# A hybrid encoder layer on eight cores: weight stream reordered, opening in column groups, low halves of weights by VectorE at fixed places

## What was changed

It changes the following:

- The order of `STREAM`, with a table `ADA_OUT` of the points in the program at which each adaLN matrix is read. The slots follow from it: matrices 8 to 14 alternate over three slots, 15 to 19 come between pieces 6 and 10, 20 to 23 beside the attention keys and values. `SPLIT_AT` is one piece ahead up to the first gate, with exceptions.
- `low_split` is now 2048 for all pieces but `P_LR` (which needs none) and the first `P_UP` (POOL). POOL keeps that one and its seven level differences.
- DVE makes the low halves of pieces 2 to 17 at fixed places in its program: between adaLN rows, inside `hgrn_keys` and `gla_keys` while ACT or PE works, and inside `own_block`. The adaLN rows have fixed places too.
- The weights of GLA keys are loaded and split at the 1024 columns that they have (`width_of`).
- The opening: the sums of squares go to four groups of 32 columns, are added up by two more products, and the root is taken with a square root and a reciprocal in place of logarithm and exponential. The starters on ZERO go first. DVE scales chunk k+1 before it takes the low half of chunk k.
- `GT_AT`, the turn of the gate rows, moves from the first query piece to the first gate piece, and its store and its two loads from pieces 17 and 23 to 26 and 29.

The diff, cut to its core (gaps are marked by a line of three dots):

```diff
-STREAM += [("w", 2)] + [("ada", e) for e in range(11, 14)] + [("w", 3), ("ada", 14), ("ada", 15)]
-for _e in range(16, NADA):
-    STREAM += [("ada", _e), ("w", _e - 12)]
-STREAM += [("w", n) for n in range(NADA - 12, NP)]
+STREAM += [("w", 2)] + [("ada", e) for e in range(11, 15)] + [("w", n) for n in (3, 4, 5, 6)] + [("ada", 15), ("w", 7)]
+STREAM += [("ada", 16), ("ada", 17), ("w", 8), ("w", 9), ("ada", 18), ("w", 10), ("ada", 19)] + [("w", n) for n in range(11, 16)]
+STREAM += [("ada", 20), ("w", 16), ("ada", 21), ("w", 17), ("ada", 22), ("w", 18), ("w", 19), ("ada", 23)]
+STREAM += [("w", n) for n in range(20, NP)]
+ADA_OUT = {8: 1.1, 9: 1.2, 10: 1.3, 11: 1.4, 12: 1.5, 13: 1.6, 14: 1.7, 15: 6.9, 16: 7.2, 17: 7.3, 18: 8.9, 19: 9.9,
+           20: 15.1, 21: 16.1, 22: 16.8, 23: 17.5}
...
-        _ahead = 1 if _e[1] in (2, 3) else 2 if _e[1] < P_HQ[0] else 4 if _e[1] in P_OUT else 3
+        _ahead = {7: 2, 12: 2, 13: 3, 14: 3, 19: 2, 20: 2}.get(_e[1], 1) if _e[1] <= P_G[0] else 4 if _e[1] in P_OUT else 3
...
 def low_split(p):
-    if p < 2:
+    if p in (P_LR, P_UP[0]):
+        return 0
+    if p < P_NQ[0]:
         return COLS
-    if p < P_NQ[0] or p == P_UP[0]:
-        return 0
     if p in P_UP + P_DN:
         return COLS
-    return 896 if p in P_PR + P_OUT else 1280
+    return COLS
...
-MIDWAY = P_HGV[1:] + P_F[0:1] + [P_GV0, P_GV1]
+MIDWAY = P_HGV[1:] + P_F[0:1] + [P_GV0, P_GV1, P_NV[1]]
...
@@ PE
+            for to in BANK + [PV]:
+                pe.matmul(to[:, :], ONES, ZERO[:, :], start=True, stop=False)
             for k in range(KD):
+                g = slice(NLR * (k % 4), NLR * (k % 4) + NLR)
                 pe.wait_ge(sq_ready, k + 1)
                 for h in range(2):
-                    last = pe.matmul(PG[:, h * HALF:(h + 1) * HALF], ONES, SQ[k % 2][:, h * HALF:(h + 1) * HALF],
-                                     start=(k == 0), stop=(k == KD - 1))
+                    last = pe.matmul(PG[g, h * HALF:(h + 1) * HALF], ONES[:, 0:NLR], SQ[k % 2][:, h * HALF:(h + 1) * HALF],
+                                     start=(k < 4), stop=(k >= 4))
                 last.then_inc(sq_used, 1)
+            for h in range(2):
+                pe.wait_ge(sq_ready, KD + h + 1)
+                pe.matmul(PM[:, h * HALF:(h + 1) * HALF], ONES, RSTD[:, h * HALF:(h + 1) * HALF], start=True, stop=True
+                          ).then_inc(sq_used, 1)
             pe.wait_ge(c_ready, 1)
-            for to in BANK + [PV]:
-                pe.matmul(to[:, :], ONES, ZERO[:, :], start=True, stop=False)
-            for n in range(2):
-                modulation_sums(n)
-                modulation_columns(n)
+            modulation_sums(0)
+            modulation_sums(1)
+            modulation_columns(0)
+            modulation_columns(1)
@@ ACT
-            step(F(RSTD[:, :], PG[:, :], ACT.Ln, bias=EP[:, 0:1], scale=1.0 / D))
+            for h in range(2):
+                c = slice(h * HALF, (h + 1) * HALF)
+                F(RSTD[:, c], PG[:, c], ACT.Copy).then_inc(sq_ready, 1)
             act.sem_inc(pg_free, 1)
-            own(act, F(RSTD[:, :], RSTD[:, :], ACT.Exp, scale=-0.5), rstd1)
+            for h in range(2):
+                c = slice(h * HALF, (h + 1) * HALF)
+                act.wait_ge(sq_used, KD + h + 1)
+                F(RSTD[:, c], PM[:, c], ACT.Sqrt, bias=EP[:, 0:1], scale=1.0 / (NLR * D)).then_inc(rstd1, 1)
...
+                if p in (P_GV0, P_GV1):
+                    high_part(high)
+                    high += 1
@@ DVE
-            dve.wait_ge(rstd1, 1)
-            for k in range(KD):
+            for h in range(2):
+                c = slice(h * HALF, (h + 1) * HALF)
+                dve.wait_ge(rstd1, h + 1)
+                step(dve.reciprocal(RSTD[:, c], RSTD[:, c]))
+            def scaled_chunk(k):
+                if k not in ADA_PE:
+                    ada_rows(k)
                 modulation(k)
                 own(dve, stt(XT[:, k, :], XT[:, k, :], SCL[:, 0, k:k + 1], RSTD[:, :], ALU.mult, ALU.mult), xs_ready)
-                if k + 1 < KD and k + 1 not in ADA_PE:
-                    ada_rows(k + 1)
+            scaled_chunk(0)
+            for k in range(KD):
+                if k + 1 < KD:
+                    scaled_chunk(k + 1)
                 dve.wait_ge(h_hi, k + 1)
...
@@ hgrn_keys(h), gla_keys(pair), own_sums, own_block
+                low_part(dve, P_F[h + 1] if h < 3 else P_GK0)
+                low_part(dve, P_HQ[0] if pair else P_GK1)
+                low_part(dve, P_NK[0])
+                low_part(dve, P_NK[1])
+                    if l in (2, 4):
+                        low_part(dve, P_NV[l // 2 - 1])
+                    if l in (1, 3, 5):
+                        ada_rows(20 + l // 2)
@@ DVE, loop over the pieces
+                if p == P_HGV[1]:
+                    for e in range(8, 14):
+                        ada_rows(e)
+                    low_part(dve, P_F[0])
+                    ada_rows(14)
+                if p == P_GK0:
+                    low_part(dve, P_GV0)
+                    ada_rows(16)
+                    ada_rows(17)
+                if p == P_GK1:
+                    low_part(dve, P_GV1)
+                    ada_rows(19)
+                if p == P_NV[1]:
+                    ada_rows(23)
...
                     hgrn_logs()
+                    ada_rows(15)
                 if p == P_GV0:
                     gla_keys(0)
+                    ada_rows(18)
                 if p == P_GV1:
                     gla_keys(1)
+                    low_part(dve, P_HQ[1])
+                    low_part(dve, P_GQ)
```

More of the change, by code:

```diff
@@ L847, in _ @@
                             turn(f"kd{c}", [KB[:, n * P:(n + 1) * P] for n in OTHER])
+                if p == NQ_AT:
+                    pe.wait_ge(nqtok_ready, 2)
+                    turn("nq", [NQTOK[:, n * P:(n + 1) * P] for n in range(4)])
+                if NA_AT <= p < NA_AT + NA_STEPS:
+                    attend(p - NA_AT)
                 if p == GT_AT:
@@ L896, in high_part @@
                 k = slot_of(p)
[L897 removed]
+                width = width_of(p)
                 act.wait_ge(raw_ld[k], 16 * NTH_LOAD[("w", p)])
```

61 lines of the change are left out of this document (27 added, 34 removed).

## What the kernel has to compute

```
mod = silu(c) @ w_ada + b_ada                       # 6 x 1024: shift, scale, gate, twice
h   = rmsnorm(x) * (1 + scale1) + shift1
p   = h @ w_in                                      # q, k, v of attention; q, k, v, g, low rank of GLA;
                                                    # q, f, i, g of HGRN2; three gates
o_na   = neighbourhood attention, 8 heads of 64, window 8 x 16 on a grid 64 wide
o_gla  = gated linear attention, both directions, decay from sigmoid(low rank)
o_hg   = the same recurrence with a forget gate f
merged = sum over b of sigmoid(gate_b) * (o_b @ w_proj_b)
x = x + gate1 * (merged @ w_out)
h = rmsnorm(x) * (1 + scale2) + shift2
x = x + gate2 * ((silu(h @ w_gate) * (h @ w_up)) @ w_down)
return rmsnorm(x)
```

## Where the time went without the edit

| | before |
|---|---|
| median of 3 runs | 683.75 us (682.06 to 684.63) |
| profiled execution, whole | 683.3 us |
| its span on the slowest core (core 2) | 681.5 us |
| spans of the cores | 667.6 to 681.5 us |
| PE busy | 571.9 us (84%) |
| DVE busy | 422.2 us (62%) |
| ACT busy | 332.4 us (49%) |
| POOL busy | 158.4 us (23%) |
| moved by DMA | 118.98 MB |

### One profiled run, no edit

The page is one execution under the profiler, slowest core; times in us unless marked ns, Lnnn a source line. Parts: engine busy times, 40 slices in busy tenths (PEclk is TensorE's granted clock), DMA queues, the critical chain, the costliest instruction groups (busy, mean ns, idle before and its releaser), DMA issues.

```text
span 681.5 us, 9814 instructions; the slowest of 8 cores (667.6 to 681.5 us)
## 1 busy us (share of the span) xinstructions
PE 571.9 (84%) x3858; PEld 501.9 (74%) x3858; DVE 422.2 (62%) x625; ACT 332.4 (49%) x426; POOL 158.4 (23%) x55
## 2 busy tenths in 40 slices
PE   1988898250899898898979999899998686999995
PEld 0467797140788488787979999788986575999884
DVE  4067753449869836428327673244469966888894
ACT  4532531112223446264474431467798237887771
POOL 0000020205002222042273321135469712000000
PEclk9989999595799899799979999999999776999999
DMA  8867543353132250420521110899779657999920
GB/s 259 278 189 221 181 144 124 123 187 122 70 120 74 108 195 1 174 73 1 147 110 63 63 46 18 247 343 329 270 263 285 241 192 271 333 332 334 336 86 32
DMA packets 21942, 118.98 MB, mean 175 GB/s; under 512 B 2168, under 2 KB 6664, under 8 KB 8840
## 3 DMA queue, kind: packets, MB, share of 16 engines
q1 hardware_dynamic: 21896, 118.35, 51.5%
HBM read 117.81 MB, written 0.53 MB: 174 GB/s over the span
## 4 chain that ended last, share of the span: by engine, by line
PE 51%; DVE 23%; DMA 11%; ACT 9%; issue 6%; SPq 1%; DVEq 0%; ACTq 0%
PE BANK L575 30%; DMA RAW<-in_stream 9%; DVE RAW L1244 5%; PE PG L677 4%; PE PM L688 3%; ACT HI L903 3%; PE PG L806 2%; DVE KB L1307 2%; DVE LO L525 2%; PE PG L701 2%; PE BANK L601 2%; DVE PX L1292 2%; DMA XT<-in_xt 2%; DVE XT L1277 2%; PE PG L722 2%
## 5 line engine op out<-in xcount | busy, mean ns | idle before, releaser
L525 POOL TENSOR_TENSOR LO<-RAW,HI 128x768 fp32r<-128x768 f32 (+2 forms) x44 | 147.8, 3369 | 375.2 <-ACT HI L903 374.9
L903 ACT ACTIVATE HI<-RAW 128x2048 fp32r<-128x2048 f32 (+1 forms) x79 | 149.7, 1898 | 103.4 <-DMA RAW<-in_stream 82.8
L575 PE MATMUL BANK<-HI,HS 128*128 128x256 f32 x880 | 164.6, 289 | 3.1 <-ACTq L970 1.6
L525 DVE TENSOR_TENSOR LO<-RAW,HI 128x2048 fp32r<-128x2048 f32 (+2 forms) x62 | 131.6, 2133 | 20.2 <-ACT HI L903 13.0
L575 PEld LDWEIGHTS BANK<-HI,HS 128*128 128x128 f32 x880 | 138.9, 194 | 5.5 <-issue 4.6
L575 PE MATMUL BANK<-HS,HI 128*128 128x512 f32 (+1 forms) x384 | 115.6, 379 | 15.4 <-POOL LO L525 15.4
L575 PE MATMUL BANK<-LO,HS 128*128 128x256 f32 x440 | 125.3, 285 | 0.0
L575 PEld LDWEIGHTS BANK<-HS,HI 128*128 128x128 f32 x384 | 73.5, 198 | 26.9 <-POOL LO L525 15.8
L575 PEld LDWEIGHTS BANK<-LO,HS 128*128 128x128 f32 x440 | 85.2, 194 | 0.0
L1244 DVE CUSTOM_DVE_ANT_0 RAW<-RAW,CB 128x1024 f32<-128x1024 f32 x36 | 51.3, 1425 | 46.6 <-DMA RAW<-in_stream 45.6
L575 PE MATMUL BANK<-HS,LO 128*128 128x512 f32 (+1 forms) x192 | 72.2, 376 | 0.0
(11 more groups left out here) (275 smaller groups left out, 902.1 us busy)
## 6 DMA issues: line engine op xcount, KB each, us to landing
RAW<-in_stream SPq DMA_DIRECT2D x102, 1024.0 KB, 7.0
XT<-in_xt SPq DMA_DIRECT2D x4, 1024.0 KB, 14.9
BIAS<-in_bias SPq DMA_DIRECT2D x8, 320.0 KB, 10.2
G<-gate_rows SPq DMA_DIRECT2D x2, 512.0 KB, 12.8
CSTG<-in_cst SPq DMA_DIRECT2D x1, 640.0 KB, 8.5
CB<-in_c SPq DMA_DIRECT2D x1, 512.0 KB, 3.8
XO<-in_xo SPq DMA_DIRECT2D x1, 512.0 KB, 12.6
NF<-in_nfin SPq DMA_DIRECT2D x1, 512.0 KB, 10.8
```

Of the source, the lines that this page charges most:

```text
L525: ins = engine.tensor_tensor(part(LO, k, *c), part(RAW, k, *c), high_cols(p, *c).bitcast(F32), ALU.subtract)
L575: last = pe.matmul(to, l, r, start=(k == 0 and m == 0), stop=(k == n - 1 and m == 2))
L903: F(high_cols(p, 0, width), part(RAW, k, 0, width), ACT.Copy).then_inc(hi_done, 1)
```

## Forecast, written ahead of the run

PE was taken as the bound except in a few places, the only source of gain. Gains of 64.4 + 1 + 5 = 70.4 off 681.5, plus 1.8 around the span and 0.5 to the median, gave 613.5 us, range 600 to 643.

## Timing with the edit

Faster: a run takes 8.2% less time than it did.

The changed kernel takes 626.56 us in the median of four runs (625.24 to 629.25), the kernel before 682.9 beside it: ratio 0.918, 95% interval 0.914 to 0.923. That is 13 us above the predicted 613.5, inside the range of 600 to 643 and at the upper edge of the forecast case's own range (600 to 627). The profiled execution has a span of 623.5 us on its slowest core (core 6), where the one before had 681.5 (core 2).

A forecast was written before the change was run, and what follows sets the result against it.

The forecast's parts named there:

- forecast case: Whole kernel: the summed gains hold, time 600 to 627 us, chance 0.60.
- rival D: Forget pieces: the hole is the loads themselves, not DVE's order, and only moves; gain 20, 663 us, chance 0.05.
- (b): Opening: sums of squares in four groups, about 1.45 us a chunk, end near 26, 5.5 us sooner.
- (c): Opening: roots and reciprocals replace logarithm and exponential; reciprocals take 2.8 us a half, 5.6 for both, on the path.
- The term for the order of the passes: Opening's eight passes: scaling the next chunk first takes ScalarE's high half off DVE's chain; 34.9 us instead of 37.
- Piece 2's low half: Behind piece 1: it ends at 95.7 us, PE is done at 92.5; a wait of 3 us, bounds 0 to 10.
- Weight 8: First GLA value piece: issue 16.4 us behind the last forget piece; piece starts 30.0 us behind it, was 28.4.
- Rival B: Levels: DVE becomes the bound, 12 us over six levels, and projections give nothing; 630 us, chance 0.09.
- -2 for weight 20's slot and its whole low half: Attention entry: issue some 16 us later, low halves before the first step 2.3 instead of 1.5; 2 us lost.
- The +3 for the gate rows: Attention: 1 MB of gate rows leaves the loads that the first steps wait for; 3 us gained at 330 GB/s.
- A: Whole kernel: weights come late, DVE stands before low halves; 3 us at ten places, 643, milder 628; chance 0.17.
- C: Fixed places: SyncE, ScalarE and DVE wait in a ring, 10 us each; slower than before, 693.5 at eight; chance 0.04.

The follow-up runs named there:

- x_poolkeys: Changed kernel, but GpSimd makes the low halves of weights 2 to 17 whole, except the low-rank piece's; 652.1 and 652.8 us, ratio 0.955.
- x_lnexp: Changed kernel, but logarithm and exponential on ScalarE replace the two square roots and two wide reciprocals; 630.9 us, ratio 0.918, control 0.9225.
- x_after3: The changed kernel without an edit, run as control on the third chip; 629.2 us in a single run.
- x_lo2: Changed kernel, but VectorE makes weight 2's low half behind adaLN pair 10 instead of pair 13; 631.2 us, ratio 0.919, control 633.9 us.
- x_w20: Changed kernel, but weight 20 is split one piece earlier; 627.4 and 628.8 us, ratio 0.915, control 629.2 us.
- x_poolrest: Changed kernel, but GpSimd again shares the low halves of query, attention, gate, projection and output weights; 631.8 to 635.9 us, ratio 0.929.

## Looking back

### Why the prediction was right and where it wasn't

**The total.** 13.1 us late: 12.4 in the span (623.5 for 611.1) and 0.7 around it. That it still lies in the forecast case's 600 to 627 is luck by a hair, as two of the four runs lie above 627, and it took two errors to the good side.

**The bulk, right.** The stage was read as DVE's order, not PE's work and not the loads (rival D), and 75 us of forget pieces without a gap is what followed, with the keys of head 0 right behind their evacuation. Counted from piece 1 the forecast gave 101.3 us to the end of the last forget piece, and 100.4 were measured. It holds with either engine (x_poolkeys); that the order carries it is what is left when the engine and the opening are taken back one by one.

**The opening, wrong: 8.5 us forecast, 0.3 measured** (1.2 in the median of the cores). Three terms of its sum were mis-sized. (b) "the sums end near 26": the groups save only 3.4 us (16.98 to 13.56), and the squares start at 14.54, behind the early root that brings its table (L931 in the chain, from 13.01): they end at 29.2. Where two squares follow each other the pairs start 3.11 us apart (17.35, 20.46 and 23.57 in x_lnexp, core 5), 1.55 a chunk for my 1.45; on core 7 of x_after3 the last squares wait for x until 24.96. (c) "5.6 for both": 6.7, 3.36 a half or 6.6 ns a column. The slope of the small reciprocals was the right kind of estimate, and 0.6 a half was not. The eight steps of the Trainium skill (VectorE: DVE Perf Modes, on the 8-slice pipeline) at 8.3 ns, my estimate from that page, would be 4.3 us a half; the measurement, between the two, decides. Then the passes, for which the clock has 34.9 us (34.0 to 69): 38.5, and 40.2 before, where the prediction had 37. PE, which idles during the reciprocals, comes back at the lower level of its clock (granted 0.65 from 40 to 50 us; its first products start 0.21 us apart, and 0.12 from 48 us on). In the rest of the passes the chain goes to and fro between engines that the sum had side by side: a modulation step on PE that ends at 54.97, the scaling on VectorE at 55.45, the next such pair at 68.55 and 69.03. How the 3.6 us divide between the two isn't measured. The term for the order of the passes had the right sign for the wrong reason: it moves piece 1 little, and pays 4 to 5 us in the chain of loads behind it.

**Piece 2's low half, right as a wait, not as a thing to be mended.** I put it at 3 us, bounds 0 to 10; PE works 7.62 of the 10 us from 94 to 104, and x_lo2 shows that three pairs could simply have gone behind it, for 4 us at the low-rank product.

**Weight 8, right nearly to the figure.** Issue 16.4 us behind the last forget piece: 17.2 measured; load 8.6: 8.37; low half's end 29.7 behind: 29.9. What I missed is what PE makes of it, in its timeline:

```profile
205.91 3.78 PE L665 MATMUL BANK<-LR,LUP 128*128 128x512 f32 x4 [6.15 <-ACTq L1063]
```

It idles 6.15 us and its next four products take 3.78, where the two before them, at 198.73, took 1.02; the stage to the next key piece is 63.7 us for my 61.0. That is 2.7 us of the shortfall.

**Queries, base scores and levels, right.** 40.5 us for 40.1, 16.5 for 17.4, and 72.5 for 72.6: VectorE is busy 56.2 of 72 us with pairs and low halves among the levels, and PE never waits. Rival B would have needed a wait here. The levels were full before too, with GpSimd's low halves; in the new order they are not, by 17.7 us (x_poolkeys). That the change of engine is needed to keep them full was in no term of the sum.

**Attention, wrong: 1 us forecast, -3.5 measured** (54.7 to 51.2). The term "-2 for weight 20's slot and its whole low half" was too small, since I took the low half for something beside the path: it stands behind VectorE's last norms of the heads (386.32 in the chain), two low halves in a row, and PE, idle meanwhile, starts with 4.51 us for 24 products that take 2.86 later. x_w20 gives 3.4 back. The +3 for the gate rows moved out of these loads doesn't show in any row.

**Projections, right in kind: 5 forecast, 6.9 measured** up to the last turn of the hidden layer, with adds that fell from 1.97 to 0.69 us; x_poolrest finds 3 to 4 of it by taking the edit back alone.

**Rivals.** A needed 3 us at ten places: VectorE stands 34.5 us in front of its low halves, but PE waits for them for only 9.6 us in all (7.2 at L585, 2.4 at L611), and before for 5.5. C and D didn't come. The shortfall of 12.4 us in the span is 8.2 in the opening, less 0.7 won in the forget pieces, 2.2 between there and the base scores, 4.5 in attention, less 1.9 in the projections, and 0.1 behind. The mechanism of the bulk was right; what failed are the sums of the opening, of the stage of weight 8 and of the entry of attention.

### What to carry to other kernels

Before a change of order, sum the waits of the bounding engine by releaser: here 52.6 us stood in two lines, and the span fell by 58.0. That the two figures are so close is in part chance, since new waits took 4 us back and PE's busy time fell by 9. After it, look at each first operation behind a fixed place in a queue: a low half behind three pairs, behind the norms or behind a second load in flight cost 3 to 5 us each, and moving one line gave it back. An operation that leaves TensorE idle costs its own time and then the slow products behind it, and one short delay at the head of a chain of loads, each released by a read, grows along it.

### What was not expected of the hardware

A reciprocal of 512 fp32 columns takes 3.36 us, nearly three times as much as a subtraction of 1024 columns (1225 ns). A VectorE operation that meets GpSimd is held until GpSimd's ends: 4.72 us and 4.58 for 0.3 each, beside low halves of 4.58 and 4.56. And the same kernel starts its low-rank product at 175.9, 179.8 and 178.5 us (median of the cores) in three profiles: a difference of a stage of 4 us means nothing without a control on the same chip.
